# Projection steps in pairs between attention jobs, with the cosine multiply moved ahead of the rotation

**Profile.** How to read it: one execution, slowest core, us unless ns; L and a number is a source line. 1 busy time by engine, 2 the same in 40 slices (tenths; PEclk the granted TensorE clock), 3 DMA queues, 4 the chain that set the end, 5 groups by cost and what they waited for, 6 DMA issues and landing times.

```text
span 1559.5 us, 20966 instructions; the slowest of 8 cores (1529.1 to 1559.5 us)
## 1 busy us (share of the span) xinstructions
PE 1302.6 (84%) x7112; PEld 624.1 (40%) x7240; DVE 504.8 (32%) x660; ACT 502.8 (32%) x1069; POOL 264.6 (17%) x268
## 2 busy tenths in 40 slices
PE   1486989778986898688619999885699999999997
PEld 0352444424442454344304444442244444444443
DVE  1335224331443244323413343583112112112222
ACT  3720343434334333534502222494111111111111
POOL 0101433222431343134010000001011111100000
PEclk9996999958996899779659999997899999999999
DMA  8531222202220212000068220477944334402332
GB/s 193 133 31 55 21 21 21 21 0 28 21 21 1 28 15 20 9 8 1 1 108 101 28 28 1 124 254 129 141 42 39 35 36 41 41 28 84 116 115 91
DMA packets 119574, 86.99 MB, mean 56 GB/s; under 512 B 102064, under 2 KB 103216, under 8 KB 119216
## 3 DMA queue, kind: packets, MB, share of 16 engines
q0 software_dynamic: 106624, 37.67, 22.7%
q1 hardware_dynamic: 12848, 47.98, 9.5%
HBM read 105.48 MB, written 16.78 MB: 78 GB/s over the span
## 4 chain that ended last, share of the span: by engine, by line
PE 72%; ACT 9%; DMA 7%; DVE 6%; issue 5%; POOL 0%; DVEq 0%; ACTq 0%; SPq 0%; POOLq 0%
PE ps L162 71%; ACT arena L173 8%; DVE arena L176 4%; DMA arena<-w_fg 3%; DMA arena<-w_abr 1%; PE ps L165 1%; DMA arena<-c_icnt 1%; DVE arena L179 1%; DMA arena<-x 1%; ACT arena L238 1%; DMA arena<-c_cs 1%; DVE arena L184 0%; POOL arena L199 0%; DVEq L73 0%; ACTq L73 0%
## 5 line engine op out<-in xcount | busy, mean ns | idle before, releaser
L162 PE MATMUL ps<-arena 128*128 128x512 bf16 (+7 forms) x6664 | 1266.0, 339 | 168.5 <-DVE arena L176 85.9
L162 PEld LDWEIGHTS ps<-arena 128*128 128x128 bf16 (+2 forms) x6792 | 593.1, 102 | 834.1 <-issue 268.8
L173 ACT ACTIVATE arena<-ps 128x256 bf16<-128x256 f32 (+7 forms) x816 | 384.7, 520 | 952.4 <-PE ps L162 947.2
L176 DVE TENSOR_TENSOR arena<-ps,arena 128x512 f32<-128x512 f32 (+4 forms) x504 | 334.1, 685 | 824.6 <-PE ps L162 560.5
L176 POOL TENSOR_TENSOR arena<-arena 128x512 bf16<-128x512 f32 x96 | 170.5, 1776 | 423.7 <-DVE arena L176 423.7
L165 PE MATMUL ps<-arena 128*128 128x128 bf16 x448 | 42.4, 251 | 79.4 <-DVE arena L179 53.5
L173 ACT ACTIVATE arena<-arena 128x1024 bf16<-128x1024 f32 (+3 forms) x120 | 90.8, 768 | 33.2 <-DMA arena<-x 20.4
L176 DVE TENSOR_TENSOR arena<-arena 128x512 bf16<-128x512 f32 (+2 forms) x72 | 79.6, 1106 | 52.9 <-ACT arena L173 38.9
L199 POOL DMA_DIRECT2D arena<-w_in x53 | 46.9, 892 | 207.7 <-PE ps L162 142.1
L179 DVE SCALAR_TENSOR_TENSOR arena<-ps,arena 128x1024 f32<-128x1024 f32 x32 | 41.0, 1282 | 123.8 <-ACT arena L173 116.4
L165 PEld LDWEIGHTS ps<-arena 128*128 128x128 bf16 x448 | 32.5, 112 | 91.8 <-issue 90.9
(11 more groups left out here) (11 smaller groups left out, 7.4 us busy)
## 6 DMA issues: line engine op xcount, KB each, us to landing
arena<-x SPq DMA_DIRECT2D x32, 512.0 KB, 5.1
y<-arena SPq DMA_DIRECT2D x32, 512.0 KB, 2.9
arena<-w_in POOLq DMA_DIRECT2D x52, 256.0 KB, 5.3
arena<-y SPq DMA_DIRECT2D x16, 512.0 KB, 4.2
arena<-w_fg POOLq DMA_DIRECT2D x22, 256.0 KB, 4.7
arena<-w_fu POOLq DMA_DIRECT2D x22, 256.0 KB, 5.6
arena<-w_fd POOLq DMA_DIRECT2D x1, 5632.0 KB, 42.9
arena<-gains SPq DMA_DIRECT2D x4, 512.0 KB, 6.6
```

Source lines behind the costliest of these rows:

```text
L162: tk.op("pe", lambda e: e.matmul(out, lhsT=lhsT, rhs=rhs, start=start, stop=stop), reads, writes, mark)
L173: tk.op("act", lambda e: e.activation(out=out, in_=in_, func=func, **kw), reads, writes)
L176: tk.op(eng, lambda e: e.tensor_tensor(out=out, in0=in0, in1=in1, op=op), reads, writes)
```

**Starting point.**

| | before |
|---|---|
| time, median of 2 runs | 1563.03 us (1562.24 to 1563.83) |
| profiled execution, its own time | 1561.15 us |
| span of its slowest core | 1559.5 us (cores 1529.1 to 1559.5) |
| PE busy, mean granted clock of that core | 1302.6 us (84%), 0.912 |
| DVE / ACT / POOL busy | 504.8 / 502.8 / 264.6 us |
| chain that ended last | PE 72%, ACT 9%, DMA 7%, DVE 6%, issue 5% |

**Computes.**

```python
h = rms_norm(x, norm_mix_pre[l])
proj = h @ w_in[l]
u_pool, q, k, v, g_pool, g_attn = jnp.split(proj, split_pts, axis=-1)
...
# apply_rope:
rot = jnp.concatenate([-xf[..., half:], xf[..., :half]], axis=-1)
out = xf * cos[None, :, None, :] + rot * sin[None, :, None, :]
...
# three head groups (window, dilation) = (128,1), (512,4), (2048,16)
for gi, (window, dil) in enumerate(ATTN_GROUPS):
    o, lse = dilated_window_attention(q[:, :, hs], k[:, :, hs], v[:, :, hs], dil, radius)
# group outputs merged with weights proportional to their softmax denominators
```

**Modification.** The steps are placed between the jobs in groups of two (a pair at about every 4.6th job, where one stood at every 2.3rd). The posts of both still run after the head of the next job, one behind the other. The cosine multiply of a q or k step moves from the finish of that step to its own post, right behind the bf16 copy. The transposed V takes banks 5 and 6 in turn instead of bank 7.

```diff
                 def rope_finish():
                     if pending[0] is None:
                         return
-                    k, a_, dstbuf, nm, tb = pending[0]
+                    ta, a_, dstbuf, nm, tb = pending[0]
                     pending[0] = None
                     k2 = G2
                     MM(bank(k2), rotR, abf[a_], reads=(("abf", a_), "smbf"), writes=(("ps", k2),), mark=True)
-                    ta = t_i[0] % 6
-                    tb2 = (t_i[0] + 1) % 6
-                    t_i[0] += 2
-                    TT(t12[ta], bank(k), cosT[:, tb * 512:(tb + 1) * 512], ALU.mult,
-                       reads=(("ps", k), "C1cs"), writes=(("t12", ta),))
+                    tb2 = t_i[0] % 6
+                    t_i[0] += 1
                     TT(t12[tb2], bank(k2), sinT[:, tb * 512:(tb + 1) * 512], ALU.mult,
                        reads=(("ps", k2), "C1cs"), writes=(("t12", tb2),))
                     TT(cm_view(dstbuf, g, tb), nat_src(t12[ta], g), nat_src(t12[tb2], g), ALU.add,
@@
                         a_ = ab_i[0] % 2
                         ab_i[0] += 1
                         ACT(abf[a_], bank(k), AF.Copy, reads=(("ps", k),), writes=(("abf", a_),))
+                        ta = t_i[0] % 6
+                        t_i[0] += 1
+                        TT(t12[ta], bank(k), cosT[:, tb * 512:(tb + 1) * 512], ALU.mult,
+                           reads=(("ps", k), "C1cs"), writes=(("t12", ta),))
                         rope_finish()
-                        pending[0] = (k, a_, dstbuf, nm, tb)
+                        pending[0] = (ta, a_, dstbuf, nm, tb)
                     return pe, post
@@
                 def vtr(half):
+                    st = {}
+
                     def pe():
-                        k = G2
+                        k = st["k"] = g3bank()
@@
                     def post():
-                        k = G2
+                        k = st["k"]
@@
                 nA, nP = len(Asteps), len(Psteps)
                 pos = {}
+                GRP = KNOB.get("pgrp", 2)
+                ngrp = (nP + GRP - 1) // GRP
                 for j in range(nP):
-                    pos.setdefault(int((j + 0.5) * nA / nP), []).append(j)
+                    pos.setdefault(int((j // GRP + 0.5) * nA / max(ngrp, 1)), []).append(j)
@@
                     for f_ in extra.get(i, ()):
                         f_()
-                    for p_ in postq:
+                    for _, p_ in postq:
                         p_()
                     postq = []
                     for j in pos.get(i, ()):
-                        for p_ in postq:
-                            p_()
-                        postq = []
+                        keep = []
+                        for jj, p_ in postq:
+                            if jj <= j - 2:
+                                p_()
+                            else:
+                                keep.append((jj, p_))
+                        postq = keep
                         Psteps[j][0]()
-                        postq.append(Psteps[j][1])
+                        postq.append((j, Psteps[j][1]))
                     tail()
```

**Predicted.** TensorE's own work was taken to bound attention and projection. Terms 33 + 9 - 14 - 12 - 5 gave +11 us, taken as +6 us for the early cosine: 1569 us, range 1544 to 1594.

**Effect.** Slower: a run takes 4.5% more time than it did.

The changed kernel takes 1632.36 us (median of 11 runs) against 1562.15 us for the kernel before (10 runs): a ratio of 1.0447, 95% interval 1.0419 to 1.0474. It is slower by 70 us, where 6 us were forecast. In some executions of any of these kernels (three of these 11) the cores of one die show a lower clock and take longer; the ratios leave such executions out.

The account below looks back on a forecast made before the run.

Parts of the forecast that it names:

- second rotation of a pair: Paired posts issue two rotations into bank 7; the second waits 1.0 us for the first's sine multiply, 33 us in all.
- hi/lo subtraction: In the three normalising units one second rotation also waits behind this 2.28 us subtraction and ScalarE passes: some 9 us.
- normalisation blocks beside a rotation: Four later blocks per unit share bank 7 with a rotation; their 1.0 us waits for VectorE's multiply go, saving 12 us.
- first normalisation block: Twice the projection work ahead of it fills perhaps 1.7 us of its 6.17 us wait, saving 5 us in three units.
- early cosine: projections that wait for their bank: The early cosine multiply frees banks sooner, which took the sum from +11 to +6 us.
- V transposes and other waits for ScalarE: The second V transpose no longer waits for the first one's bank; about 14 us saved, 12.2 of it transpose waits.
- TensorE sets the pace: Where attention and projection pair up, TensorE's matmuls run nearly back to back, so only waits and clock can change.
- a risk: Strongest way to slower: new waits in normalising units hold TensorE's clock down longer, giving about 1600 us.

**Why the prediction was wrong.**

The forecast was 1569 us, range 1544 to 1594, little changed or slightly slower; measured were 1632.4 us against 1562.2 us. The direction was right, and for the reason given, the paired rotations; the size was not.

The main cause of the 70 us is that the posts of two steps are issued behind one head, so that two rotations follow each other into the one PSUM bank 7 and two V copies stand before an exponential. With the steps still in pairs but the second post issued three jobs after them, the kernel took 1561.5 us, 71 us less than the change and as much as before it. With single steps and the posts alone in pairs it took 1588.3 us, against 1537.3 us with both single (+51 us); the waits for ScalarE were the same in both (22.1 and 22.2 us), so this is nearly all the rotations' price. With the change as it is, but the second V copy alone one job later, it took 1613.3 us, 19 us less. The pairs of steps with posts apart cost 24 us. The whole grouping costs 95 us, of which the other parts of the change (early cosine, two banks for V) give back some 25 us.

The prediction's sum against what the traces show, in us, for the stretch from the first score matmul to the last matmul with V (596 us before, 665 us after). The waits are added up one by one from the timelines of TensorE. What is lost to the clock is, here and below, the length of a stretch times what its granted clock lacks to 1.00, summed over pieces of 1 us; a plain unit is one without normalisation.

| term | forecast | measured |
|---|---|---|
| second rotation of a pair, 33 of them, with the hi/lo subtraction in front of three | +33 +9 | +53.5 |
| normalisation blocks beside a rotation | -12 | -8 (13.1 us gone, 5.0 new) |
| first normalisation block, three units | -5 | +0.9 |
| early cosine: projections that wait for their bank | -5 | -15.3 |
| V transposes and other waits for ScalarE | -14 | +5 |
| issue | none | -7 |
| clock | none | +31 |
| all | +6 | +60 of the 69 |

The last 9 us are busy time of TensorE that neither explains.

Point by point:

- **TensorE sets the pace, and only waits and clock can move the time: right.** Waits rose from 86.2 to 115.2 us in the attention stretch (+29), and the time lost to the halved clock from 74 to 106 us (+31).
- **The sum had no term for the clock: the step that failed.** The clock stood only as a risk, for the units with normalisation, at about 1600 us. It is the largest part of the loss, and it did not fall where the risk was seen: those units lost 57 us to it before and 64 us after, all others together 18 us before and 42 us after. In one plain unit it was 0.77 and 0.64 in the stretches that begin with waits of 1.97 and 1.83 us.
- **The term of -14 us for the V transposes: wrong in its sign.** Their wait, in fact 12.1 us, did go. But with the two steps in a pair both V copies stand before the last exponential on ScalarE, and the P times V matmuls behind it wait 21.1 us where they hardly waited before. Net it is +5 us of waits for ScalarE (27.6 to 32.8), and clock on top: issuing only the second copy one job later took 19 us off. Here the prediction followed the bank and not ScalarE's order.
- **Two rotations into one bank cost 1.0 us a pair, 33 us in all: the mechanism was right, the size too small.** In a plain unit the three waits were 1.01, 0.95 and 1.97 us; the long one has an output add of VectorE in front of the sine multiply, for which the prediction had no term. The +9 us for the hi/lo subtraction was about right: in the three units the rotation behind it waits 3.4 to 4.1 us, of which some 1 us is the price of the pair itself. With single steps and only the rotations in pairs, waits for VectorE rose by 29.5 us and the time by 43 us. The Trainium skill, "Perfetto Trace Analysis", section "Optimizing Tensor Performance", says that independent matmul groups should rotate through different PSUM banks, so that the emptying of one overlaps the next group's matmuls; the trace agrees, and the waits of 0.94 us and more are what one bank for all rotations costs.
- **The term of -12 us for normalisation blocks beside a rotation: right in the main.** The four waits of about 1.0 us in each such unit went (13.1 us in all), but the rotation behind three blocks in a row now waits 1.0 us, and a block behind a rotation 0.65 us.
- **The term of -5 us for more work ahead of the first block: wrong.** That block waited 6.17, 6.17 and 4.69 us in the three units before, and 5.96 us in each after.
- **The early cosine was priced at -5 us: too low.** Before, the cosine multiply was in VectorE's queue behind an output add, and the projection matmuls that reuse its bank waited 1.0 to 1.2 us twice in each of seven plain units, 15.3 us in all. In one of them:

```profile
396.97 3.10 PE L162 MATMUL ps<-arena 128*128 128x512 bf16 x23 [1.03 <-DVE arena L176]
...
403.98 12.92 PE L162 MATMUL ps<-arena 128*128 128x512 bf16 x96 [1.05 <-DVE arena L176]
```

and the same unit with single steps and the early cosine, where no wait of a projection is longer than 0.16 us:

```profile
371.44 7.74 PE L162 MATMUL ps<-arena 128*128 128x512 bf16 x53 [0.16 <-ACT arena L173]
...
386.59 15.57 PE L162 MATMUL ps<-arena 128*128 128x512 bf16 x114 [0.16 <-issue]
```

With the grouping alone undone the kernel took 1537.3 us (ratio to before 0.9843, interval 0.9797 to 0.9888). How these 25 us split between cosine and V banks was not measured by a run of its own. In waits, the projections' 15 us are gone there, and the transposes' fell from 12.1 to 0.7 us while other waits for ScalarE rose by 7 us.

What stays open: why pairs of steps cost 24 us even with posts apart (their waits are 9 us longer, and 11 us are clock), and what decides whether a wait is followed by a halved clock. A second bank for the rotations wasn't tried: the scores, outputs and projections hold the other seven.

**What to carry to other kernels.**

When steps are batched on the leading engine, look at what their deferred parts share: a single PSUM bank or one place in ScalarE's queue turns the batch into a chain of round trips, here 0.9 to 2 us for each second rotation and 1.8 to 2.0 us for each pair of V copies. Batch the leading engine's work, if at all, apart from the posts, and leave enough jobs between the posts to cover the round trip; one job between them took only about 0.4 us off waits of about 1 us. Look as well at what else is in the follower's queue at that moment: one output add of 1.06 us made a wait of 1 us into one of 2 us. Where the trace shows a halved clock, give it a term in the sum and not only a place in the range.

**What the runs showed of the hardware.**

The clock was the surprise. In the changed kernel it fell to its lower level (0.50) behind many of the new waits, though these are short: about 1 or 2 us in all plain units but the first. Of the 11 waits of 1.83 to 1.97 us behind two V copies, 10 had a fall within 4 us of their end. Of the seven waits of 1.97 to 1.99 us before a rotation in the plain units behind the first, five were followed by one within 3 us. Of the 14 waits of 0.94 to 1.01 us in the same units, two were.

The length of a wait alone doesn't tell whether the clock halves. With single steps and posts in pairs, the plain units behind the first had 14 waits of 1.98 to 2.06 us, and 8 of them were followed by a fall; a plain unit with waits of 2.00 and 2.06 us ran at 1.00 throughout. With single steps and only the rotations in pairs, the 14 waits of 1.38 to 1.70 us in such units had none behind them. What decides it isn't shown: units with the same work and the same waits came out both ways.

The V copies are part of why the changed kernel lost 106 us to the clock where the one with single steps and paired posts lost 66 us, though TensorE waited the same 82 us for VectorE in both. With the second V copy one job later the loss was 88 us (82.8 us of such waits). The other 22 us go with the pairs of steps and stay open.

A fall right behind a long wait fits the Trainium skill, "TensorE: Matmul & The Clock Gate", section "What's actually happening", by which the clock is set by how busy TensorE has been of late. The Trainium skill, "Perfetto Trace Analysis", section "Matmul Optimizations", asks for matmuls executed back to back in batches for that reason. In this kernel, where small matmuls fill the time between, batches of two steps made the clock no better with posts apart (71 us lost, single steps 60), and worse with paired posts (106 against 66 us, and 18 of these 40 go with the V copies).
